# Filling the two result banks of the second token half one after the other

## What was changed

In `by_rows` the last two chunks of half 1 run once for bank 3 (n = 1) and then once for bank 2 (n = 0), each bank with a signal of its own. Squares and products of half 1 take bank 3 on its signal and then bank 2 on its own. In normed stages (tags with a dot) each product of half 1 waits for the squares of its bank, and ScalarE's second square no longer waits for VectorE's product. The signal of chunk count - 2 now comes in the n = 0 pass.

```diff
-                def one(k, kk, a):
+                def one(k, kk, a, parts=(0, 1)):
...
-                        for n in range(2):
+                        for n in parts:
...
-                for a in range(2):
+                for k in (count - 2, count - 1):
+                    eng.wait_ge(*s_lo.at(AT[f"{stage}.{k}"]))
+                    for kk in range(2):
+                        ready(2 * k + kk)
+                        ins = one(k, kk, 0)
+                ins.then_inc(*s_mm.up((stage, 0)))
+                for n in (1, 0):
                     for k in (count - 2, count - 1):
-                        c = AT[f"{stage}.{k}"]
                         for kk in range(2):
-                            if a == 0:
-                                eng.wait_ge(*s_lo.at(c))
-                                ready(2 * k + kk)
-                            ins = one(k, kk, a)
-                        if a == 1 and k == count - 2:
-                            ins.then_inc(*s_mm.up(c))
-                    ins.then_inc(*s_mm.up((stage, a), *([c] if a else [])))
+                            ins = one(k, kk, 1, (n,))
+                        if n == 0 and k == count - 2:
+                            ins.then_inc(*s_mm.up(AT[f"{stage}.{k}"]))
+                    if n:
+                        ins.then_inc(*s_mm.up((stage, 1, n)))
+                ins.then_inc(*s_mm.up((stage, 1, 0), AT[f"{stage}.{count - 1}"]))
...
             def factor_of_result(tag, banks, a):
 
-                eng.wait_ge(*s_mm.at((banks, a)))
-                squares(work[2 * a], att[:, 2 * a, :], a, 0).then_inc(*s_squared.up((tag, a)))
-                eng.wait_ge(*s_z.at((tag, a)))
-                squares(work[2 * a + 1], att[:, 2 * a + 1, :], a, 1)
+                if a:
+                    eng.wait_ge(*s_mm.at((banks, 1, 1)))
+                    squares(work[2], att[:, 3, :], 1, 0).then_inc(*s_squared.up((tag, 1, 1)))
+                    eng.wait_ge(*s_mm.at((banks, 1, 0)))
+                    squares(work[3], att[:, 2, :], 1, 1).then_inc(*s_squared.up((tag, 1, 0)))
+                else:
...
-                if normed and n == 0:
-                    eng.wait_ge(*s_squared.at((tag, a)))
-                    half_of_result(tag, a)
+                if normed and a:
+                    eng.wait_ge(*s_squared.at((tag, 1, n)))
+                    if n:
+                        half_of_result(tag, 1)
+                elif normed and n == 0:
+                    eng.wait_ge(*s_squared.at((tag, 0)))
+                    half_of_result(tag, 0)
                 else:
-                    eng.wait_ge(*s_mm.at((banks, a)))
+                    eng.wait_ge(*s_mm.at((banks, 1, n) if a else (banks, 0)))
                 ins = tt(by_token(buf)[:, a, part], att[:, 2 * a + n, :], row_of(tag)[:, part], ALU.mult)
-                if normed and n:
-                    ins.then_inc(*s_z.up((tag, a)))
+                if normed and n and a == 0:
+                    ins.then_inc(*s_z.up((tag, 0)))
```

More of the change, by code:

```diff
@@ L929, in factor_of_result @@
             def factor_of_result(tag, banks, a):
-                eng.wait_ge(*s_mm.at((banks, a)))
-                squares(work[2 * a], att[:, 2 * a, :], a, 0).then_inc(*s_squared.up((tag, a)))
-                eng.wait_ge(*s_z.at((tag, a)))
-                squares(work[2 * a + 1], att[:, 2 * a + 1, :], a, 1)
+                if a:
[4 more added lines that the diff above has]
+                else:
+                    eng.wait_ge(*s_mm.at((banks, 0)))
+                    squares(work[0], att[:, 0, :], 0, 0).then_inc(*s_squared.up((tag, 0)))
+                    eng.wait_ge(*s_z.at((tag, 0)))
+                    squares(work[1], att[:, 1, :], 0, 1)
                 eng.wait_ge(*s_half_mean.at((tag, a)))
```

## The computation

```python
# first block, one layer (d_ff 2816)
x = x + gate1 * (merged @ w_out)
x = x + gate2 * ((gelu(u_gate) * u_val) @ w_down)
x = rmsnorm(x, g_final)
# second block, two layers l, three sub-stages s each: swiglu, mixer, swiglu
x = x + res_w * (1 + gate) * rms_norm(y, g_post)   # y = (silu(h@w_gate)*(h@w_up))@w_down, or merged@w_out
h = rms_norm(x, g_pre) * (1 + scale) + shift       # input of the next sub-stage
```

## Where the time went without the edit

| | |
|---|---|
| time, median of 3 (lowest to highest) | 1719.59 us (1719.06 to 1722.53) |
| profiled execution, its time as its span | 1720.9 us |
| TensorE matmul busy | 1672.2 us, 97% |
| VectorE busy | 1260.3 us, 73% |
| ScalarE busy | 873.5 us, 51% |
| chain that ended last: TensorE, VectorE, ScalarE | 85%, 6%, 4% |
| granted TensorE clock, mean | 0.998 |

### Profiler output for the unedited kernel

The page is one execution under the profiler, slowest core; times in us unless marked ns, Lnnn a source line. Parts: engine busy times, 40 slices in busy tenths (PEclk is TensorE's granted clock), DMA queues, the critical chain, the costliest instruction groups (busy, mean ns, idle before and its releaser), DMA issues.

```text
span 1720.9 us, 29645 instructions
## 1 busy us (share of the span) xinstructions
PE 1672.2 (97%) x12368; PEld 1557.1 (90%) x12368; DVE 1260.3 (73%) x1835; ACT 873.5 (51%) x1221; POOL 21.7 (1%) x39
## 2 busy tenths in 40 slices
PE   3999999998999999999999999999999999999998
PEld 3999999987999889989989998999889989989996
DVE  7777889987778666676878766777666676878553
ACT  4555466553544365666463345543365666463442
POOL 0000000000000000000000000000000000000000
PEclk9999999999999999999999999999999999999999
DMA  9878746786677944746548786677744846546552
GB/s 385 330 256 254 265 168 230 209 317 246 241 280 276 293 171 179 223 170 223 209 157 288 288 236 230 240 276 280 293 164 177 224 173 230 209 150 254 196 173 109
DMA packets 71077, 398.92 MB, mean 232 GB/s; under 512 B 8224, under 2 KB 8736, under 8 KB 36256
## 3 DMA queue, kind: packets, MB, share of 16 engines
q1 hardware_dynamic: 67968, 387.56, 64.0%
q0 software_dynamic: 2976, 9.47, 1.6%
HBM read 395.92 MB, written 1.08 MB: 231 GB/s over the span
## 4 chain that ended last, share of the span: by engine, by line
PE 85%; DVE 6%; ACT 4%; DVEq 2%; DMA 1%; issue 1%; SPq 1%; ACTq 0%
PE att L650 19%; PE lin L473 18%; PE lin L474 18%; PE lin L475 18%; DVE lo L1284 2%; PE att L753 2%; ACT hi L902 2%; PE lin L513 2%; PE lin L515 2%; PE lin L523 1%; PE att L805 1%; DVEq L1649 1%; DMA ada_s<-in_ada 1%; PE pt L782 1%; ACT work L927 1%
## 5 line engine op out<-in xcount | busy, mean ns | idle before, releaser
L1284 DVE TENSOR_TENSOR lo<-raw,hi 128x2048 fp32r<-128x2048 f32 x262 | 600.1, 2291 | 283.9 <-ACT hi L902 283.7
L473 PE MATMUL lin<-h_hi,hi 128*128 128x256 f32 x2448 | 692.0, 283 | 0.9 <-DVE work L1644 0.7
L474 PE MATMUL lin<-h_lo,hi 128*128 128x256 f32 x2448 | 684.1, 279 | 0.0
L475 PE MATMUL lin<-h_hi,lo 128*128 128x256 f32 x2448 | 682.1, 279 | 0.0
L902 ACT ACTIVATE hi<-raw 128x2048 fp32r<-128x2048 f32 x262 | 500.7, 1912 | 191.0 <-PE att L650 125.5
L473 PEld LDWEIGHTS lin<-h_hi,hi 128*128 128x128 f32 x2448 | 459.9, 188 | 4.9 <-issue 4.7
L474 PEld LDWEIGHTS lin<-h_lo,hi 128*128 128x128 f32 x2448 | 460.3, 188 | 2.0 <-issue 1.9
L475 PEld LDWEIGHTS lin<-h_hi,lo 128*128 128x128 f32 x2448 | 460.1, 188 | 0.0
L1300 DVE CUSTOM_DVE_ANT_0 ada_w<-ada_w,cs 128x1024 f32<-128x1024 f32 x179 | 217.5, 1218 | 12.2 <-DMA ada_w<-in_ada 12.0
L1137 ACT ACTIVATE work<-lin 128x256 f32<-128x256 f32 x88 | 33.9, 386 | 283.4 <-PE lin L475 274.9
L650 PE MATMUL att<-hi,act_lo 128*128 128x512 f32 x440 | 135.5, 389 | 0.0
(11 more groups left out here) (296 smaller groups left out, 2054.6 us busy)
## 6 DMA issues: line engine op xcount, KB each, us to landing
raw<-in_w SPq DMA_DIRECT2D x269, 1024.0 KB, 4.9
ada_w<-in_ada SPq DMA_DIRECT2D x179, 512.0 KB, 5.1
ada_s<-in_ada SPq DMA_DIRECT2D x13, 512.0 KB, 15.1
bias<-in_bias POOLq DMA_DIRECT2D x16, 256.0 KB, 4.4
ffn_row<-rows POOLq DMA_DIRECT2D x5, 512.0 KB, 9.7
x<-in_x SPq DMA_DIRECT2D x1, 1024.0 KB, 9.6
dcon<-in_dcon SPq DMA_DIRECT2D x1, 1024.0 KB, 10.6
ra<-rows POOLq DMA_DIRECT2D x2, 512.0 KB, 5.6
```

The costliest lines, as they stand in the source:

```text
L473: mm(out, w_hi, a_hi, start=start, stop=False, skip_group_check=skip)
L474: mm(out, w_hi, a_lo, start=False, stop=False, skip_group_check=skip)
L475: return mm(out, w_lo, a_hi, start=False, stop=stop, skip_group_check=skip)
L1284: tt(lo[c % SPLIT][:], raw[:, c % RAW, :], hi[c % SPLIT][:].bitcast(F32), ALU.subtract).then_inc(*s_lo.up(c))
```

## Expected

TensorE was taken to bound the kernel until each stage's last att matmul, then the ScalarE and VectorE chain to the transposes. Five normed boundaries 10.25, out 0.6, end -0.73: 10.1 us slower, 1729.7 us, range 1725 to 1733.

## Timing with the edit

Run time went up by 0.73%.

| | before | after |
|---|---|---|
| time, median (lowest to highest) | 1719.66 us (1719.06 to 1722.53), 4 runs | 1733.5 us (1731.98 to 1733.94), 4 runs |
| profiled execution: its time, its span | span 1720.9 us | 1733.32 us, span 1731.5 us |
| mean granted TensorE clock | 0.998 | 0.995 |
| chain: TensorE, VectorE, ScalarE | 85%, 6%, 4% | 88%, 4%, 3% |

The kernel became slower: the medians differ by 13.8 us, and the ratio of after to before is 1.0073 (95% interval 1.0062 to 1.0085), which is 12.6 us. The two profiles differ by 10.6 us only; the profiled execution of before was a long one of its kind, since 13 later executions of before had spans of 1716.1 to 1719.0 us.

A forecast was written before the change was run, and what follows sets the result against it.

The forecast's parts named there:

- the late signal: At stage boundaries other than the end, the signal of chunk count - 2 comes after 18 of 24 matmuls, 1.36 us later.
- ScalarE's split would move by 1.36 us: ScalarE's split of half a weight chunk, which waits for that signal, starts 1.36 us later, at about 1257.81.
- the scaled x: At five normed boundaries, the scaled x that the transposes wait for starts near 1262.55 instead of 1260.50, 2.05 us later.
- The loss at the out stage: The out stage, which is not normed, loses about 0.6 us behind VectorE's L1293.
- the gain at the end: At the kernel's end one ScalarE square instead of two follows the last matmul, so the end comes 0.73 us sooner.
- the sum: Over the whole kernel: 10.25 + 0.6 - 0.73 = 10.1 us slower, so 1729.7 us.
- a term that was too large: Five normed boundaries, each 2.05 us longer, give 10.25 us.
- The strongest way to the other side: Other waits absorb the later split; every normed boundary gains 0.73 us, giving 1715.2 us; faster by over 0.2% had chance 0.06.
- VectorE's 0.33 us: At a normed boundary VectorE has only 0.33 us of slack between L1293 and L1410.

## Review

### Why the kernel became slower, and where the prediction stood

The change makes the kernel 13.8 us slower (1719.66 to 1733.5 us), and the main cause is the signal that frees the buffer of an out or down stage's last weight chunk but one (count - 2). With the last matmuls of the second token half ordered by banks, both passes read that chunk, so its signal comes after 18 of the 24 matmuls instead of after 12, 1.36 us later. ScalarE's half split (the rounding of half of a later weight chunk, which goes into that buffer) waits for it, and the squares of the result and VectorE's products stand behind that split in program order. With nothing but this signal given late, the kernel before took 1727.4 us, 7.8 us more; with the signal early again, the changed kernel took 1720.75 us.

**What was right.** The prediction said that the late signal, and not the matmuls, would decide, that ScalarE's split would move by 1.36 us and that the scaled x, for which TensorE's transposes wait, would come 2.05 us later at each of five normed boundaries (from a stage post0, post1 or post2 to the next stage). The split moved by 1.36 us and the scaled x by 1.91 us; these boundaries grew by 1.92 us where the clock held. Of that, 1.32 us came from the signal alone and 0.56 us from the products' waits behind the squares with the order by banks. The loss at the out stage (0.6 us said, 0.58 us in the profile) and the gain at the end (0.73 us said, 0.61 us found) were there too. The gain exists only at the end, where nothing stands between ScalarE and a bank that is ready.

**Where the size fell short.** Forecast were 1729.7 us and a range of 1725 to 1733 us. The median of 1733.5 us lies 0.5 us above the range; the measured ratio of 1.0073 puts it at 1732.2 us. The step that failed is in the sum: it added the longer boundaries at full clock, and so put at nothing what TensorE's new idle does to the clock, though the trace of before showed such a fall at the down boundary, with an idle of 6.6 us and 6.9 us at 1.2 GHz. At three of the five boundaries the granted clock fell from 2.4 to 1.2 GHz for 3.4 us right after an idle of about 2 us, the four fillers behind it took 3.21 instead of 1.89 us, and the boundary grew by 2.71 us instead of 1.92, which is 2.4 us in all. With that idle filled by more fillers the profile shows none of these falls, and the kernel took 1729.5 us. That this is within 0.2 us of the forecast is luck in part: the falls account for 2.4 us of the difference to the changed kernel's median, and 1.6 us of it lies elsewhere. The forecast was also helped by a term that was too large, 10.25 us for the five boundaries where they cost 9.6 us at full clock.

The Trainium skill, "TensorE: Matmul & The Clock Gate", "Part 1: The HAM clock gate", says that a gate gives the array one of two clocks, set by how busy the engine has been recently. The trace agrees in so far as the first three boundaries ran at a mean of 0.87 with the idle and at 1.00 with fillers in it; why the other two boundaries of the changed kernel, with the same idle, kept 1.00 is open.

**The account.** Five boundaries at 1.92 us make 9.6 us, three falls at 0.79 us 2.4 us, out 0.6 us, the end -0.6 us: 12.0 us. The measured ratio makes 12.6 us, with a 95% interval of 10.7 to 14.6 us; the medians differ by 13.8 us, of which 1.8 us are not placed. Single executions of one kernel scatter by 2 us and more, and two sources of that are seen in the profiles. One is the up stages: stages with the same work took 183.3 or 184.5 us, both in one and the same execution, as matmuls follow each other every 116.7 or every 117.8 ns with the clock at 1.00. The other is the down boundary, where VectorE waited between 0 and 1.65 us for a DMA and the boundary took 15.5 to 17.5 us. What sets either was not tried.

**The strongest way to the other side**, that other waits take up the delay and each boundary gains the 0.73 us of the end, did not happen. Behind the split the normed boundaries had no slack but VectorE's 0.33 us between its half split and its first product, and with the signal alone given late 1.32 of the 1.36 us arrived at the next stage.

### What to carry to other kernels

When an order of matmuls is changed so that one result is complete sooner, look also for the buffer that is now read for longer, and for what waits for its release; here a result 2.7 us earlier was bought with a release 1.36 us later, and the second was on the path at the five normed boundaries and at out. Here ScalarE and VectorE did their work in program order, so a wait in front of unrelated work delayed all that followed: at the end of 1.post0 bank 3 was complete 2.7 us before the last matmul ended, and its squares still started 1.4 us after that end, behind the half split. A result that is ready earlier is worth something only where its consumer stands idle for it, which was so at the end of the kernel alone (0.61 us). And when a longer wait of TensorE is forecast, add a term for its clock, 0.8 us for each of the three falls here, or fill the wait.

### What the runs showed of the hardware beside this

In the changed kernel's profile a TensorE idle of 1.98 us between fillers and transposes was followed by 3.4 us at 1.2 GHz at three boundaries, and an idle of 1.98 or 1.99 us at two others was not; neither was the longer idle of 2.19 us at the out boundary (granted clock 1.00 from 216 to 236 us). So the length of the idle alone does not decide. With an idle of 1.4 us (the kernel before with the signal given late) no fall showed at any of the five in the profile, nor with 0.26 us (the changed kernel with more fillers). A fall of 3.4 us cost 0.79 us at a boundary, less than half its length; 0.67 us of what it took went into a wait of TensorE that had been there without it.
